# Taking the weighted sums of gathered expert rows two groups at a time, alternating between column halves of TensorE

### What is the reference?

```python
act = gelu(einsum('nd,nhkd->nhk', hb, expert_u[eidx]))
return einsum('nhk,nhkd->nd', g * act, expert_v[eidx])
```

### What was edited?

`sums` now takes groups `k` and `k + 1` and is called at every even `k` with the two groups before it, and once more at a block's end. For each 512-column half of `YY` it issues the product of group `k` and then that of group `k + 1`. It waits until the weights of both are written. `v_done` is counted at each group's last product, as before, so that both counts now come at the end of the pair.

```diff
-                pe.wait_ge(diag_done, NG * e + k + 1)
+                pe.wait_ge(diag_done, NG * e + k + 2)
                 if k == 0 and some(e):
                     pe.wait_ge(y_ready, e)
-                o = slice(0, w) if smp else slice(k % FOLD * HALF, (k % FOLD + 1) * HALF)
                 for half in range(2):
-                    mm = pe.matmul(YY[o, half * 512:(half + 1) * 512], dg[:, k % DG, 0:w],
-                                   ring[:, k % RING, D + half * 512:D + (half + 1) * 512],
-                                   start=(k == 0 if smp else k < FOLD),
-                                   stop=(k == groups_of(e) - 1 if smp else k >= NG - FOLD), skip_group_check=True)
-                mm.then_inc(v_done, 1)
+                    for j in (k, k + 1):
+                        o = slice(0, w) if smp else slice(j % FOLD * HALF, (j % FOLD + 1) * HALF)
+                        mm = pe.matmul(YY[o, half * 512:(half + 1) * 512], dg[:, j % DG, 0:w],
+                                       ring[:, j % RING, D + half * 512:D + (half + 1) * 512],
+                                       start=(j == 0 if smp else j < FOLD),
+                                       stop=(j == groups_of(e) - 1 if smp else j >= NG - FOLD), skip_group_check=True)
+                        if half:
+                            mm.then_inc(v_done, 1)
 
             def group(e, k):
-                if k:
-                    sums(e, k - 1)
+                if k and k % 2 == 0:
+                    sums(e, k - 2)
 
-            iterate(pe, project, step, group, lambda e: None, lambda e: sums(e, groups_of(e) - 1),
+            iterate(pe, project, step, group, lambda e: None, lambda e: sums(e, groups_of(e) - 2),
                     prologue=lambda: None)
```

### Where does the old version spend its time?

One profiled execution on the slowest core, in us unless ns is written; L12 is line 12 of the kernel. 1 busy time (PEld: TensorE's weight loads), 2 busy tenths in 40 slices (PEclk: granted clock), 3 DMA queues, 4 the chain that ended last, 5 costly groups with the idle time before them and its releaser, 6 DMA issues.

```text
span 3669.7 us, 39556 instructions
## 1 busy us (share of the span) xinstructions
PE 2996.9 (82%) x11936; PEld 1438.1 (39%) x11936; DVE 2442.2 (67%) x6416; ACT 1581.2 (43%) x4303; POOL 1301.7 (35%) x1139
## 2 busy tenths in 40 slices
PE   6975578887888788878988799878987898858887
PEld 2632335243434253435334443435343543312331
DVE  1224585776777758684868586856777486956785
ACT  0211255634563446334643565345643474334333
POOL 0030132433353324442443234423443244335344
PEclk6886788998999899999999999989998999979899
DMA  9586489999999999999999999999999999989998
GB/s 378 53 300 230 179 333 362 366 371 355 402 410 423 408 366 416 408 421 375 396 416 426 375 390 411 424 381 368 408 410 416 366 398 413 412 342 427 409 415 369
DMA packets 249212, 1369.59 MB, mean 373 GB/s; under 512 B 41135, under 2 KB 68367, under 8 KB 95517
## 3 DMA queue, kind: packets, MB, share of 16 engines
q0 software_dynamic: 156672, 1124.27, 75.5%
q1 hardware_dynamic: 92325, 242.78, 18.5%
HBM read 1353.33 MB, written 32.93 MB: 378 GB/s over the span
## 4 chain that ended last, share of the span: by engine, by line
PE 33%; DVE 25%; DMA 16%; ACT 10%; issue 5%; SPq 1%; POOL 1%; DVEq 0%; ACTq 0%; POOLq 0%
PE YY L1929 16%; DMA ring<-experts_dram,idxc 12%; DVE ring L1709 9%; PE TT L1916 3%; DMA wq<-wi_scratch 3%; PE TT L1865 3%; DVE yac L1405 3%; PE M L1854 2%; PE SS L1870 2%; ACT dg L1380 1%; ACT gw L1372 1%; ACT L1370 1%; PE V L1865 1%; SPq L1078 1%; DVE pair L1465 1%
## 5 line engine op out<-in xcount | busy, mean ns | idle before, releaser
L1929 PE MATMUL YY<-ring,dg 128*64 128x512 f32 (+1 forms) x4224 | 1755.9, 649 | 488.5 <-ACT dg L1380 468.8
L1208 POOL DMA_INDIRECT ring<-experts_dram,idxc x1056 | 1254.0, 1188 | 1950.8 <-PE YY L1929 1708.6
L1709 DVE CUSTOM_DVE_ANT_0 ring<-ring,h2c 128x1024 f32<-128x1024 f32 x1056 | 1258.5, 1223 | 313.5 <-DMA ring<-experts_dram,idxc 302.6
L1929 PEld LDWEIGHTS YY<-ring,dg 128*64 128x64 f32 (+1 forms) x4224 | 472.8, 143 | 1490.7 <-ACT dg L1380 787.3
L1370 ACT ACTIVATE ga<-act 128x1 f32<-128x1 f32 x1056 | 210.1, 199 | 786.1 <-DVE act L1709 783.4
L1380 ACT ACTIVATE dg<-fold,gw 128x64 f32<-128x64 f32 x1024 | 356.1, 348 | 97.7 <-PE YY L1929 3.3
L1372 ACT ACTIVATE gw<-ga,gc 128x1 f32<-128x1 f32 x1056 | 311.1, 295 | 34.3
L1405 DVE SCALAR_TENSOR_TENSOR yac<-win,cw,yac 128x128 f32<-128x128 f32 x960 | 262.2, 346 | 0.0
L1854 PEld LDWEIGHTS M<-fT,wq 128*128 128x128 f32 x1728 | 202.3, 196 | 43.9 <-issue 43.9
L1854 PE MATMUL M<-fT,wq 128*128 128x128 f32 (+1 forms) x1728 | 211.8, 282 | 0.0
L1334 ACT ACTIVATE win<-M 128x256 f32<-128x256 f32 x64 | 24.6, 384 | 340.8 <-PE M L1854 340.8
(11 more groups left out here) (381 smaller groups left out, 2843.3 us busy)
## 6 DMA issues: line engine op xcount, KB each, us to landing
wq<-wi_scratch SPq DMA_DIRECT2D x56, 1024.0 KB, 9.2
wq<-wq_scratch SPq DMA_DIRECT2D x54, 1024.0 KB, 8.8
wa<-w_ada_dram SPq DMA_DIRECT2D x12, 2048.0 KB, 16.4
shared<-wq_scratch SPq DMA_DIRECT2D x18, 1024.0 KB, 8.9
ring<-experts_dram,idxc POOLq DMA_INDIRECT x1056, 11.2
shared<-wi_scratch SPq DMA_DIRECT2D x14, 1024.0 KB, 10.6
wi_scratch<-w_in_dram SPq DMA_DIRECT2D x10, 1024.0 KB, 13.0
wq_scratch<-w_query_dram SPq DMA_DIRECT2D x8, 1024.0 KB, 12.5
```

The costliest lines, as they stand in the source:

```text
L1208: pool.indirect_dma_start(ring[:, k % RING, :], None, I["experts"], bass.IndirectOffsetOnAxis(idxc[:, k:k + 1], 0)).then_inc(g_in[k % RING ...
L1709: v.tensor_tensor_reduce(out=u, in0=u, in1=h2, scale=1.0, scalar=0.0, op0=ALU.mult, op1=ALU.add, accum_out=act8[:, k % RING:k % RING + 1]) ...
L1929: mm = pe.matmul(YY[o, half * 512:(half + 1) * 512], dg[:, k % DG, 0:w], ring[:, k % RING, D + half * 512:D + (half + 1) * 512], start=(k ...
```

### How fast was the old version?

| | before |
|---|---|
| median of 3 executions | 3664.67 us (3663.43 to 3669.02) |
| the profiled execution's own time | 3671.41 us |
| its span | 3669.7 us |
| TensorE matmul busy | 2996.9 us (82%) |
| VectorE busy | 2442.2 us (67%) |
| ScalarE busy | 1581.2 us (43%) |
| GpSimd busy | 1301.7 us (35%) |
| mean granted clock of TensorE | 0.912 of full speed |
| moved by DMA | 1369.59 MB, mean 373 GB/s |
| gathers (software queue), share of 16 DMA engines' span | 1124.27 MB, 75.5% |
| other transfers (hardware queue), the same | 242.78 MB, 18.5% |

### Faster or slower?

Slower: a run takes 1.5% more time than it did.

The kernel with the change took 3728.22 us (median of 3; 3716.44 to 3732.79) against 3664.67 us. The ratio on record is 1.0153, with a 95% interval from 1.013 to 1.0176 (the quotient of the two medians is 1.0173): slower by 1.5%, outside the forecast range and on the other side. The profiled execution took 3732.79 us, its span is 3731.1 us.

What follows compares the result with a forecast made beforehand. The prediction took transfers to bound the kernel, with little of TensorE's 440 us saving on the path. From 3664.67 us it counted on 30 us of 60 or more in transfer time, giving 3635 us, range 3580 to 3678 us.

Steps and rivals of the forecast that it cites:

- The transfers bound the kernel: Gather transfers: DMA share 0.99 at 402 GB/s between 1800 and 2200 us, a 1 MB group taking about 2.6 us.
- Alternating makes a pair 0.86 us shorter, 440 us in all on TensorE: Sums on TensorE: three half changes per pair instead of one, 0.86 us less each, 440 us over 512 pairs.
- the two rows that it used: Matmul times on TensorE: twelve take 4.27 us for three groups, 5.64 us in sampled rows always writing the same columns.
- Earlier issues bring 30 of 60 us back: Gather queue: idle transfer time and a rate moving toward 428 GB/s could return 60 us or more; 30 counted on.
- The average share of 0.99: DMA share between 1800 and 2200 us, read as transfers never idle for long.
- The later release of every second slot costs 25 us, in the case against: Ring short at bursts: 0.1 us for each of 256 pairs, 25 us, 3690 us; slower by over 0.2%: 0.18.

Runs made afterwards that it cites:

- pairs in turn: The change without its alternation, four matmuls of the even group and then four of the odd one: 3734.59 us against 3670.58 us, ratio 1.0177.

### Why was the prediction wrong?

The main cause of the outcome is the pairing, not the alternation. The sum of an even group is counted one group later, so its ring slot is refilled later: with only the counts put in pairs, and TensorE's work, order and waits left alone, the kernel before went from 3670.58 to 3701.02 us, a ratio of 1.0071 where the change has 1.0153. As far as the runs tell, the rest came with the common wait, in which TensorE starts a pair only when both groups' weights are written: with the common wait and no alternation the ratio was 1.0177 (1.0155 to 1.0199); with a wait of its own for each group, the two still summed one behind the other, it was 1.0076 (even group counted with the odd one, interval 1.0048 to 1.0104) and 1.0121 (each counted at its own end, interval 1.0079 to 1.0164).

- **The transfers bound the kernel.** This held, and cuts both ways. Idle transfer time from 640 to 3400 us was 66 us before and 105 us after; most of the 61 us between the two profiled spans is there.
- **Alternating makes a pair 0.86 us shorter, 440 us in all on TensorE.** The size came out near, the reason was wrong, so the agreement is luck. The forecast took 0.43 us of overlap at each change of half, but the two rows that it used (twelve matmuls without such a change 5.64 us, with two of them 4.27 us) differ by 0.69 us for each. The sums became 407 us shorter, and a pair takes 1.94 us at full clock, the time of one group. But with the four matmuls of the even group issued before the four of the odd one a pair takes 1.94 us as well. The two halves overlap as soon as both groups' weights are there; the kernel before already had this in places where two groups were ready together.
- **Earlier issues bring 30 of 60 us back.** This is the step that failed: shorter products were to let gathers be issued earlier, and half of some 60 us of idle transfer time and rate was to come back. The slots were refilled in twos instead, the queue's mean wait for one rose from 3.2 to 4.2 us, the rate between 1800 and 2200 us fell from 402 to 394 GB/s, and idle transfer time rose by 39 us. The average share of 0.99 said little of the places where the ring runs short. At the start of one block a stretch of 40 us had a DMA share of 0.90 before and 0.80 after.
- **The later release of every second slot costs 25 us, in the case against.** This was the right mechanism and nearly its size (30 us alone), but it explains half of the loss and was given a chance of 0.18. In the diff the delay is certain: each even group is counted one group later. What could be doubted was the gain set against it.
- **What the prediction left out: the common wait and the clock.** `diag_done` at k + 2 keeps TensorE idle while the even group's weights are ready. Idle time ahead of the sums rose from 488.5 to 883.4 us and the granted clock fell from 0.912 to 0.821. Of 286 pairs that stood alone between 1000 and 3000 us, 100 took over 2.9 us instead of 1.94 us, the mean being 2.54 us. Which ones follows the idle time just before: with under 1 us of it 137 pairs took 2.02 us in the mean, with over 3 us 63 pairs took 3.51 us. At the start of one block, 32 matmuls that the change does not touch went from 7.15 to 9.71 us; this happened at four of seven starts, before at one, and at one too with a wait of its own for each group. The page "TensorE: Matmul & The Clock Gate" of the Trainium skill, under "What's actually happening", says that the throttled clock is the default and activity lifts it. The trace agrees, with 3.68 us for a pair after 3.85 us of idle time.

What stays open is the share of the clock. In the runs that tell anything of it the common wait and the low clock came and went together. Filling TensorE with products of zero weights after each pair raised the clock to 0.921 but took 3853.31 us, since the filler takes time of its own. By the net price from that run, 14% of the TensorE time added, the 407 us saved would be worth a rough estimate of 57 us, and the lateness and the wait would cost about 120 us together; the price may not hold for time taken out. The move of the even group's products alone measured 1.0121 (1.0079 to 1.0164), and with late counts on top 1.0076 (1.0048 to 1.0104). Late counts were expected to cost more, not less; the intervals overlap, and the order of the two isn't explained. So by these runs the late release costs 0.7% alone and up to 1.2% with the move, the common wait 0.6 to 1.0%, and how they add up is not settled.

### What carries over to other kernels?

When two units of work are joined so that an engine takes them in one piece, ask first what each was handing back on its own: here a slot freed one unit later cost 0.7% in a ring that feeds a nearly full transfer queue, while 407 us less busy time on an engine that also waits turned into 395 us more waiting. Let each part wait for its own input; here a common wait lengthened the idle time ahead of the piece, and the granted clock that the piece was to profit from fell with it. And look in the trace of the kernel before whether the overlap sought is already there where the inputs happen to be ready.

### What did the runs show of the hardware?

Products that use different column halves of TensorE, and so write different partitions of `YY`, ran side by side without being alternated: four matmuls of 512 columns for partitions 0 to 63 followed by four for partitions 64 to 127 took 1.94 us, as four alone take 1.93 us, and the weight loads came two at a time, 0.43 us apart:

```profile
1407.34 0.20 PEld L1930 LDWEIGHTS YY<-ring,dg 128*64 128x64 f32 x4
1407.82 0.15 PEld L1930 LDWEIGHTS YY<-ring,dg 128*64 128x64 f32 x2 [0.28 <-issue]
1408.25 0.15 PEld L1930 LDWEIGHTS YY<-ring,dg 128*64 128x64 f32 x2 [0.28 <-issue]
```

This is from the kernel with pairs in turn. "TensorE: Matmul & The Clock Gate" of the Trainium skill, section "The mechanism", has matmuls start and end strictly in program order. In that order the fifth matmul could not start before the fourth, and by an estimate from the spacing of 0.43 us the eight would take at least seven times 0.43 us, or 3.0 us. The measured 1.94 us decides against it for column halves. In the kernel before, where two groups happened to be ready, eight took 1.94 us too, and the next work on TensorE began 1.88 us after their start:

```profile
1447.43 1.94 PE L1929 MATMUL YY<-ring,dg 128*64 128x512 f32 x8
1449.31 3.70 PE L1916 MATMUL TT<-w_o,fT 128*128 128x512 f32 x8
```

Where the second group's weights came later, part of the overlap was lost: in the kernel before, three groups in a row took 4.27 us.
